# Shared expert as eight items of three rounded products, 16-bit table compares, and five of eight Fourier residues

## Chip, core and metric

The kernel runs on one core of a Trainium2 chip. TensorE (PE, its weight loads are PEld), VectorE (DVE), ScalarE (ACT), GpSimd (POOL) and the queue engine SyncE (SP) each follow a list of instructions of their own and meet at semaphores. The metric is the device time of one execution in microseconds (us); lower is better.

## The reference

One encoder layer on 1024 rows of 1024 values, in float32:

```python
xn = rms_norm(x, g1);  z = xn @ W_in
A = spatial_gating(gelu(z[:, :1024]))                  # 8 heads
B = real(fft2(z[:, 1024:].reshape(1024, 8, 64), axes=(0, 2), norm='ortho'))
h = x + concat(rms_norm(A), rms_norm(B)) @ W_out
hn = rms_norm(h, g2)
eidx, w = route(hn)                                    # 8 of 64 experts a row
routed = sum over the row's experts of w * ((silu(hn @ Wg) * (hn @ Wu)) @ Wd)
shared = (silu(hn @ Sg) * (hn @ Su)) @ Sd              # 256 inner columns
y = rms_norm(h + routed + shared, gf)
```

## The kernel before

The rows are worked in eight chunks of 128. The program is written out by hand, engine by engine, and no scheduler moves anything; the order of the code is the order on the engine. The stages that matter here are these, with the times of the profiled execution.

**Fourier stage (176 to 232 us).** The DFT over 1024 positions is split by the residue `s0` of the output position modulo 8. A round multiplies in float32 by the channel table (`chan`, L575: four products of 256 columns for residues 0 and 4, eight for the others), ACT and DVE move the two halves to `V`, two float32 products of 512 columns by the position table follow (`posn`, L587), ACT squares, POOL takes the root, DVE writes the normed rows `yb` (L1179), and PE turns them (`turn_b`, L596) for ACT to store into `T` in steps of 8 columns (L922). In each round ACT and DVE also split one eighth of `W_out` into a rounded high part and a rest (L931, L1185).

**`W_out` stage (232 to 336 us).** For each chunk PE runs 48 products (`w_o`, L624), turns the normed rows of the chunk ahead (`turn_hn`) and multiplies the one before that by the router (`router`, L641). The products are three rounded ones for each float32 one: high by high, high by rest, rest by high. DVE picks the experts of a chunk (`route`).

**Shared expert and tables (336 to 460 us).** `s_gate_up` (L659) multiplies the shared gate and up weights by `T` in float32, eight groups of eight products of 512 columns, and `s_down` (L669) does the down product in eight chunks of four. Between them DVE builds the tables that say which rows belong to which item of 128 rows: small dependent steps (`step` waits for each), then for every chunk 8 `mark` and 8 `pick` compares (`slot_marks`, L1358 and L1360) that PE multiplies (`table`, L676). From the sum DVE makes `idx_all`, and POOL gathers the rows of the first items. DVE adds the shared result to `h` (`y0`, L1446), SP stores it as the first copy of `y`; the second copy was zeroed early.

**The items (460 to 1290 us).** 93 items of 128 rows. For each PE turns the gathered rows (L473), does gate and up as 24 rounded products (L739), turns the gated rows (L761) and does down as 12 (L753). ACT and DVE split each expert's weights in place; SP loads them up to two experts ahead (`load_gu`, `load_dn`). POOL adds the results into the two copies of `y` by turns. The last items and the final norm end at 1349.6 us.

Of the kernel before, what the change touches and what calls it, by code (L numbers as in the profile page):

```python
# [23 lines left out]
P = 128  # L24
D = 1024
# [34 lines left out]
R8 = 0.5 ** 0.5  # L60


def build(nc, x, g1, w_in, ln_g, ln_b, wsT, bsT, ga, gb, w_out, g2, w_router, rbias, wg, wu, wd,
          sg, su, sd, dft_pos, dft_ch, gf, out, hn_d, y_d):
    ctx = ExitStack()
    with ctx:
# [43 lines left out]
        sgu_w = place("sgu_w", [P, 2, KD, F], F32, W_AT + 32 * KB)  # L110
        u_sb = place("u_sb", [P, NC, DA], F32, U_AT)
# [7 lines left out]
        hsT = place("hsT", [P, KF, S], F32, S_AT)  # L119
        dpos = place("dpos", [P, 2, 8, P], F32, D_AT)  # L120
        sd_w = place("sd_w", [P, KF, D], F32, D_AT)
        g1_row = place("g1_row", [P, D], F32, R_AT)
# [4 lines left out]
        pick = [place("pick0", [P, 2, TOPK, P], F16, R_AT), place("pick1", [P, 2, TOPK, P], F16, R_AT + 6 * KB + 256)]  # L127
        rt_a = place("rt_a", [P, NC, NE], F32, R_AT + 4 * KB)
        mark = place("mark", [P, 4, TOPK, TAB], F16, W_AT)
# [10 lines left out]
        s_tmp = place("s_tmp", [P, 2, 512], F32, W_AT + 24 * KB)  # L140
# [21 lines left out]
        item8 = place("item8", [P, NC, TOPK], F32, M_AT + 512)  # L162
        place8 = place("place8", [P, NC, TOPK], F32, M_AT + 768)
# [59 lines left out]
        def sem(name):  # L223
# [4 lines left out]
        s_wi = [sem(f"w_in_uv_in{k}") for k in range(KD)]  # L228
        s_g1, s_wib, s_small, s_dft = sem("g1_in"), sem("w_in_b_in"), sem("small_in"), sem("dft_in")
        s_wo_in, s_sh_in, s_sd_in, s_gf = sem("w_out_in"), sem("shared_in"), sem("shared_down_in"), sem("gf_in")  # L230
# [18 lines left out]
        s_woh, s_wol, s_ch, s_cl = (sem(n) for n in ("w_out_high", "w_out_rest", "cat_high", "cat_rest"))  # L249
# [3 lines left out]
            "shared_gu", "shared_silu", "shared_h", "shared_down", "y0_ready", "dump_zeroed"))  # L253
        s_yst = [sem("y0_stored_low"), sem("y0_stored_high")]
# [4 lines left out]
        s_gates, s_gst, s_zst = sem("gates_ready"), sem("gates_stored"), sem("second_copy_zeroed")  # L259
# [27 lines left out]
        y2_flat = y_d[ROWS:2 * ROWS, :].rearrange("(p r) (a f) -> p (r a) f", p=P, f=P)  # L287
        dump_flat = y_d[S:ROWS, :].rearrange("p (a f) -> p a f", f=P)
        spread = lambda ap, n: ap.rearrange("(a n) -> a n", a=1).to_broadcast([P, n])
# [41 lines left out]
        def _(sp):  # L331
# [27 lines left out]
            sp.dma_start(y2_flat, zero[:, None, :].to_broadcast([P, (ROWS // P) * KD, P])).then_inc(s_zst, 16)  # L359
# [10 lines left out]
            sp.wait_ge(s_v, 8)  # L370
            sp.dma_start(sgu_w[:, 0, :, :], sg.rearrange("(p k) f -> p k f", k=KD)).then_inc(s_sh_in, 16)
            sp.dma_start(sgu_w[:, 1, :, :], su.rearrange("(p k) f -> p k f", k=KD)).then_inc(s_sh_in, 16)
            sp.wait_ge(s_y, 8)
            sp.dma_start(sd_w[:, :, :], sd.rearrange("(k p) d -> p k d", p=P)).then_inc(s_sd_in, 16)
# [13 lines left out]
            sp.sem_inc(s_rg, 1)  # L388

# [23 lines left out]
            gu_landed(0, 1)  # L413
            dn_landed(1, 1)

            def store_y0(c):
                sp.wait_ge(s_y0, c + 1)
                sp.dma_start(yv[c], xh[:, c, :]).then_inc(s_yst[c // 4], 16)

            store_y0(0)  # L420
            store_y0(1)
            load_next_gu(2, 1)
            for c in range(2, NC):
                store_y0(c)
# [44 lines left out]
        def _(pe):  # L469
# [47 lines left out]
            def z_b(g):  # L517
                th, et = g // 4, g % 4
                if g == 0:
                    pe.wait_ge(s_wib, 16)  # L520
# [30 lines left out]
            for c in range(NC):  # L551
# [3 lines left out]
                for k in range(4):  # L555
# [4 lines left out]
            terms = {0: [(0, 0)], 4: [(1, 0)], 1: [(2, 0), (3, 2)], 7: [(2, 0), (3, 1)], 2: [(4, 0), (5, 2)],  # L560
                     6: [(4, 0), (5, 1)], 3: [(6, 0), (7, 1)], 5: [(6, 0), (7, 2)]}

            def chan(s0):
                if s0 < 2:

                    pe.wait_ge(s_ze, 8)
                    pe.wait_ge(s_bf, BUTTERFLY)
                    pe.wait_ge(s_dft, 32)
# [10 lines left out]
            def posn(s0):  # L579
                pe.wait_ge(s_va, s0 + 1)  # L580
                pe.wait_ge(s_vd, s0 + 1)
                if s0 < 2:
                    pe.wait_ge(s_tae, NC)
                else:
                    pe.wait_ge(s_yb, s0 - 1)
# [5 lines left out]
            def turn_b(s0):  # L591
                pe.wait_ge(s_yb, s0 + 1)
                if s0 >= 2:
                    pe.wait_ge(s_tbe, s0 - 1)
                for k in range(4):
                    tr = pe.transpose(ps[6 + s0 % 2][:, k * P:(k + 1) * P], yb[:, s0, k * P:(k + 1) * P], ident[:, :])  # L596
                tr.then_inc(s_tb, 1)

            for s0 in range(NC + 2):
                if s0 < NC:  # L600
                    chan(s0)
                if 1 <= s0 <= NC:
                    posn(s0 - 1)
                if s0 >= 2:
                    turn_b(s0 - 2)
# [39 lines left out]
            for c in range(NC + 2):  # L645
                if c < NC:
                    w_o(c)
                if 1 <= c <= NC:
# [3 lines left out]


            def s_gate_up(q, j):
                th, ft = q // 2, q % 2
                if q >= 2 and j == 0:
                    pe.wait_ge(s_hm, q - 1)
                for k in range(KD):
                    mm = pe.matmul(ps[2 * (q % 2) + j][:, :], sgu_w[:, j, k, ft * P:(ft + 1) * P],  # L659
                                   T[:, k, th * 512:(th + 1) * 512], start=(k == 0), stop=(k == KD - 1))  # L660
                if j == 1:
                    mm.then_inc(s_q, 1)

            def s_down(c):
                if c >= 2:
                    pe.wait_ge(s_y0, c - 1)
                for half, bank in enumerate(((0, 4), (6, 7))[c % 2]):
                    for k in range(KF):
                        mm = pe.matmul(ps[bank][:, :], hsT[:, k, c * P:(c + 1) * P],  # L669
                                       sd_w[:, k, half * 512:(half + 1) * 512], start=(k == 0), stop=(k == KF - 1))  # L670
                mm.then_inc(s_sdn, 1)

            def table(c):
                pe.wait_ge(s_pick, c + 1)
                for k in range(TOPK):
                    mm = pe.matmul(ps[5][:, 0:TAB], pick[c // 2 % 2][:, c % 2, k, :], mark[:, c % 4, k, :],  # L676
                                   start=(c == 0 and k == 0), stop=(c == NC - 1 and k == TOPK - 1))
                mm.then_inc(s_table, 1)

            pe.wait_ge(s_sh_in, 32)  # L680
            pe.wait_ge(s_hx, 2 * NC)
            pe.wait_ge(s_t3a, NC)
            pe.wait_ge(s_t3d, NC)
            s_gate_up(0, 0)

            pe.wait_ge(s_mask, 1)
            pe.wait_ge(s_sc, NC)
            flat = mask[:, :, :].rearrange("p c e -> p (c e)")
# [1036 lines left out]
```

## Time and profile before

| | us |
|---|---|
| median of 3 runs | 1352.02 (1351.67 to 1352.15) |
| profiled execution | 1351.28 |
| its span | 1349.6 |
| PE busy in the span | 1308.5 |
| DVE / ACT / POOL busy | 867.9 / 742.2 / 466.4 |
| 16 DMA engines, mean rate | 250 GB/s |

The span runs from the first to the last instruction of the profiled execution; 1.7 us lie around it. Busy time says how long an engine held an instruction. The chain of waits, followed back from the last instruction, says what set the end.

### The profile page before, as it was taken

The numbers are of one execution on the slowest core, as the hardware profiler recorded it, in microseconds if no ns is written. First come the engines' busy times: TensorE is split into PE (matmuls) and PEld (weight loads), VectorE is DVE, ScalarE is ACT, GpSimd is POOL, SyncE is SP. The second block draws the span as 40 slices with busy tenths as digits, with TensorE's granted clock in tenths as the row PEclk, the third lists the DMA queues.
The fourth block names the chain that finished last, engine by engine and source line by source line (L and its number), as shares of the span: only waits on it lengthen the run. The fifth ranks groups of instructions, "written<-read, shape, count | busy, mean of one in ns | idle before, by whom it ended". The sixth has DMA issues, their size and how long they took to land.

```text
span 1349.6 us, 26810 instructions
## 1 busy us (share of the span) xinstructions
PE 1308.5 (97%) x6030; PEld 1030.8 (76%) x6032; DVE 867.9 (64%) x1333; ACT 742.2 (55%) x1044; POOL 466.4 (35%) x608
## 2 busy tenths in 40 slices
PE   6999988999999999999999999999999999999996
PEld 5885465888544788888888888888888888888885
DVE  5430544254585668677777677776777686767767
ACT  5320235121102567676777677767777677767763
POOL 2431301000002244444444444444444444444463
PEclk9999988999899999999999999999999999999999
DMA  9604032010044699999999999999999999999989
GB/s 346 188 20 168 0 124 94 32 40 39 24 188 134 235 333 335 338 324 296 335 333 322 324 329 335 333 319 326 340 335 315 331 335 344 321 303 332 341 249 261
DMA packets 88307, 338.03 MB, mean 250 GB/s; under 512 B 12496, under 2 KB 23760, under 8 KB 71504
## 3 DMA queue, kind: packets, MB, share of 16 engines
q1 hardware_dynamic: 60912, 251.58, 48.7%
q0 software_dynamic: 27360, 86.01, 26.3%
q8 instruction: 18, 0.29, 0.1%
q14 instruction: 17, 0.14, 0.0%
HBM read 288.99 MB, written 65.27 MB: 262 GB/s over the span
## 4 chain that ended last, share of the span: by engine, by line
PE 92%; DVE 2%; DMA 2%; issue 1%; POOL 1%; ACT 1%; DVEq 0%; POOLq 0%; ACTq 0%; SPq 0%
PE ps L739 37%; PE ps_out L753 18%; PE ps L473 7%; PE ps L624 7%; PE ps L490 7%; PE ps L659 4%; PE ps L526 4%; PE ps L575 2%; PE ps L761 1%; PE ps_out L641 1%; DMA yb_in<-y_rows_dram 1%; PE ps L669 1%; PE ps_out L669 1%; PE ps L587 1%; DVE ya_in L1481 1%
## 5 line engine op out<-in xcount | busy, mean ns | idle before, releaser
L739 PE MATMUL ps<-w_gu,xTh 128*128 x1488 | 467.7, 395 | 1.1 <-DVE xTl L1390 1.0
L1219 DVE TENSOR_TENSOR w_gu<-raw_gu,w_gu (+1 forms) x256 | 296.7, 1220 | 69.6 <-ACT w_gu L974 69.6
L739 PEld LDWEIGHTS ps<-w_gu,xTh 128*128 128x128 f32 x1488 | 273.1, 188 | 54.4 <-issue 2.1
L739 PE MATMUL ps<-w_gu,xTl 128*128 x744 | 291.1, 391 | 0.0
L974 ACT ACTIVATE w_gu<-raw_gu (+1 forms) x256 | 249.9, 1048 | 0.7 <-issue 0.7
L753 PE MATMUL ps_out<-w_dn,hTh 128*128 x744 | 242.2, 407 | 0.0
L1609 POOL DMA_INDIRECT y_rows_dram<-ob,idxs x90 | 146.6, 1629 | 143.6 <-ACT ob L995 137.4
L1226 DVE TENSOR_TENSOR w_dn<-raw_dn,w_dn (+1 forms) x128 | 151.4, 1224 | 21.2 <-ACT w_dn L978 19.2
L739 PEld LDWEIGHTS ps<-w_gu,xTl 128*128 128x128 f32 x744 | 139.6, 188 | 28.9
L753 PEld LDWEIGHTS ps_out<-w_dn,hTh 128*128 128x128 f32 x744 | 133.1, 189 | 25.3 <-issue 0.2
L753 PE MATMUL ps_out<-w_dn,hTl 128*128 x372 | 145.9, 392 | 0.0
L1593 POOL COPY gate<-Xg 128x1 f32 x93 | 47.6, 512 | 278.7 <-PE ps L473 176.2
L989 ACT ACTIVATE xTh<-ps 128x512 fp32r<-128x512 f32 x186 | 101.1, 595 | 59.5 <-PE ps L473 59.5
L1390 DVE TENSOR_TENSOR xTl<-ps,xTh 128x512 fp32r<-128x512 f32 x186 | 119.4, 684 | 18.4 <-ACT xTh L989 18.4
L978 ACT ACTIVATE w_dn<-raw_dn (+1 forms) x128 | 128.5, 1054 | 2.4 <-SPq L411 0.5
L1583 POOL DMA_INDIRECT Xg<-hn_rows_dram,idxg x94 | 100.9, 1073 | 76.5 <-POOL idxg L1580 74.4
L984 ACT ACTIVATE hs<-ps 128x256 f32<-128x256 f32 x93 | 35.7, 384 | 154.3 <-PE ps L739 154.3
L1383 DVE SCALAR_TENSOR_TENSOR hh<-hs,gate,ps 128x256 f32<-128x256 f32 x93 | 44.3, 477 | 106.5 <-ACT hs L984 106.5
L473 PEld LDWEIGHTS ps<-ident,Xg 128*128 128x128 f32 x744 | 97.1, 190 | 8.1 <-issue 0.5
L1531 POOL TENSOR_SCALAR rs<-ms 128x1 f32<-128x1 f32 x40 | 22.2, 554 | 232.2 <-ACT junk L844 231.0
L473 PE MATMUL ps<-ident,Xg 128*128 128x128 f32 x744 | 97.4, 274 | 0.0
L995 ACT ACTIVATE ob<-ps_out 128x1024 f32<-128x1024 f32 x92 | 93.9, 1021 | 0.0
(248 smaller groups left out, 1620.4 us busy)
## 6 DMA issues: line engine op xcount, KB each, us to landing
raw_gu<-in_w_gate SPq DMA_DIRECT2D x64, 1024.0 KB
raw_gu<-in_w_up SPq DMA_DIRECT2D x64, 1024.0 KB
raw_dn<-in_w_down SPq DMA_DIRECT2D x64, 1024.0 KB
y_rows_dram<-zero SPq DMA_DIRECT2D x1, 4608.0 KB, 20.0
x_ring<-in_x SPq DMA_DIRECT2D x8, 512.0 KB, 4.6
w_in_sb<-in_w_in SPq DMA_DIRECT2D x8, 512.0 KB, 10.1
xh<-in_x SPq DMA_DIRECT2D x8, 512.0 KB, 7.3
w_out_sb<-in_w_out SPq DMA_DIRECT2D x1, 4096.0 KB, 12.8
```

The costliest lines, as they stand in the source:

```text
L473: last = pe.transpose(ps[banks[k // 4]][:, (k % 4) * P:(k % 4 + 1) * P], src[:, k:D:KD], ident[:, :])
L490: mm = pe.matmul(ps[2 + 2 * (c % 2) + half][:, :], x_[:, c % 2, k, :], w_, start=(k == 0 and n == 0), stop=(k == KD - 1 and n == 2))
L739: mm = pe.matmul(ps[3][:, :], x_[:, k, :], w_gu[:, bass.ds(at, 1), part, :, k, :], start=(k == 0 and part == 0 and x_ is xTh), stop=(k == ...
L753: mm = pe.matmul(ps[6 + half][:, :], h_[:, k, :], w_dn[:, bass.ds(at, 1), part, k, half * 512:(half + 1) * 512], start=(k == 0 and part == ...
L974: act.activation(gu_part(w_gu[:, :, 0, :, :, :], at, m), gu_part(raw_gu, at, m), ACT.Copy).then_inc(s_hg, 1)
L978: act.activation(w_dn[:, bass.ds(at, 1), 0, k, :], raw_dn[:, bass.ds(at, 1), k, :], ACT.Copy).then_inc(s_hd, 1)
L989: act.activation(xTh[:, half * 4:half * 4 + 4, :], ps[1 + half][:, :].rearrange("p (k t) -> p k t", k=4), ACT.Copy).then_inc(s_xa, 1)
L1219: dv.tensor_tensor(gu_part(w_gu[:, :, 1, :, :, :], at, m), gu_part(raw_gu, at, m), gu_part(w_gu[:, :, 0, :, :, :], at, m).bitcast(F32), AL ...
L1226: dv.tensor_tensor(w_dn[:, bass.ds(at, 1), 1, k, :], raw_dn[:, bass.ds(at, 1), k, :], w_dn[:, bass.ds(at, 1), 0, k, :].bitcast(F32), ALU.s ...
L1390: dv.tensor_tensor(xTl[:, part, :], ps[1 + half][:, :].rearrange("p (k t) -> p k t", k=4), xTh[:, part, :].bitcast(F32), ALU.subtract).the ...
L1583: gp.indirect_dma_start(out=Xg[:, u, :], out_offset=None, in_=hn_d[:, :], in_offset=bass.IndirectOffsetOnAxis(ap=idxg[:, u:u + 1], axis=0) ...
L1609: gp.indirect_dma_start(out=y_d[:, :], out_offset=bass.IndirectOffsetOnAxis(ap=idxs[:, u:u + 1], axis=0), in_=ob[:, u, :], in_offset=None, ...
```

## The change

- *Fourier.* Only residues 0 to 4 go through `chan` and `posn`. Rows of residue 8 - s0 are the mirror of those of s0: the channel order is changed on the host so that a mirrored channel is one of three column blocks, DVE writes the mirrored rows in three pieces (62, 4 and 62 columns of each 128), and PE turns them with a matrix that also reverses the positions (`swap`, a plain float32 product of 128 columns). The split of `W_out` takes two eighths a round.
- *Shared expert.* Eight items of 128 rows, each with 24 rounded products for gate and up, two turns and 12 rounded products for down. ACT and DVE split the shared weights during the `W_out` stage and each chunk of `T` before its item. ACT evacuates each result to `ob`, and SP stores it as the second copy of `y`. The first copy is `h` itself, stored in the `W_out` stage. The zeroing of the second copy and the additions `y0` go.
- *Tables.* Marks and picks of two chunks are one 16-bit compare each on DVE; ACT multiplies the marks by the token number afterwards. In memory the eight choices of a slot now lie side by side, so a table product reads every eighth 16-bit value.
- *Order.* First gate and up loads wait for the first two shared items, first down loads and first gathers for the last shared gate/up product, since these take the memory of the shared weights.

```diff
+            sp.wait_ge(s_yb, NC)
+            sp.wait_ge(s_tb, NC)
+            sp.dma_start(sd_w[:, :, :], sd.rearrange("(k p) d -> p k d", p=P)).then_inc(s_sh_in, 16)
...
+                sp.dma_start(yv[c], xh[:, c, :]).then_inc(s_yst[max(c // 2 - 1, 0)], 16)
...
+            sp.wait_ge(s_q, 2)
             for j in range(2):
-                e = look(sp, 2, j, NE - 1)
-                load_gu(sp, e, 1 - j)
-                load_dn(sp, e, 1 - j)
+                load_gu(sp, look(sp, 2, j, NE - 1), 1 - j)
+
+            def store_shared(c):
+                sp.wait_ge(s_y0, c + 1)
+                sp.dma_start(yv2[c], ob[:, c % 2, :]).then_inc(s_shst[c % 2], 16)
+
+            store_shared(0)
             sp.wait_ge(s_gu_in[1], 32)
             sp.sem_inc(s_rg, 1)
...
+            for c in range(2, 4):
+                store_shared(c)
+            sp.wait_ge(s_q, NC)
+            for j in range(2):
+                load_dn(sp, look(sp, 2, j, NE - 1), 1 - j)
+            store_shared(4)
+            store_shared(5)
             dn_landed(1, 1)
-
...
-            terms = {0: [(0, 0)], 4: [(1, 0)], 1: [(2, 0), (3, 2)], 7: [(2, 0), (3, 1)], 2: [(4, 0), (5, 2)],
-                     6: [(4, 0), (5, 1)], 3: [(6, 0), (7, 1)], 5: [(6, 0), (7, 2)]}
+            terms = {0: [(0, 0)], 4: [(1, 0)], 1: [(2, 0), (3, 2)], 2: [(4, 0), (5, 2)], 3: [(6, 0), (7, 1)]}
...
+                    if s0 <= HALF:
+                        tr = pe.transpose(to, block_, ident[:, :])
+                    else:
+                        tr = pe.matmul(to, block_, swap[:, :], start=True, stop=True)
...
+                for k in [2 * q + r for q in quarters for r in range(2)]:
+                    for n, (x_, w_) in enumerate(((x_high, sgu_high), (x_high, sgu_rest), (x_rest, sgu_high))):
+                        mm = pe.matmul(ps[2 + c % 2][:, :], x_[:, k, :], w_[:, :, k, :],
+                                       start=(k == 0 and n == 0), stop=(k == KD - 1 and n == 2))
+                if 3 in quarters:
+                    mm.then_inc(s_q, 1)
...
+            def shared_down(c):
+                pe.wait_ge(s_hql, c + 1)
+                if c == 0:
+                    pe.wait_ge(s_sgl, 4 + KF)
+                    pe.wait_ge(s_sc, NC)
+                else:
+                    pe.wait_ge(s_y0, c)
+                h_high, h_rest = hq_high[:, c % 3, :, :], hq_rest[:, c % 3, :, :]
+                for half in range(2):
+                    cols_ = slice(half * 512, (half + 1) * 512)
+                    for k in range(KF):
+                        for n, (h_, w_) in enumerate(((h_high, sd_high), (h_high, sd_rest), (h_rest, sd_high))):
+                            mm = pe.matmul(ps[6 + half][:, :], h_[:, k, :], w_[:, k, cols_],
+                                           start=(k == 0 and n == 0), stop=(k == KF - 1 and n == 2))
...
+            shared_gu(0, (0, 1))
+            turn_hn(NC - 1)
+            router(NC - 2)
+            shared_gu(0, (2, 3))
+            router(NC - 1)
+            shared_gu(1, range(4))
+            shared_gu(2, (0, 1))
+            count_products()
+            shared_turn(0)
+            shared_gu(2, (2, 3))
...
+            chunk_products()
+            shared_gu(3, (3,))
+            shared_turn(2)
+            shared_down(0)
+            turn_cols()
+            shared_gu(4, (0, 1))
...
+            two_tables(0)
+            shared_down(2)
+            two_tables(1)
+            shared_gu(6, (0, 1))
+            shared_turn(5)
+            shared_gu(6, (2, 3))
+            two_tables(2)
+            shared_down(3)
+            shared_gu(7, (0, 1))
...
+            shared_down(4)
+            shared_turn(7)
+            shared_down(5)
...
+            def shared_out(c):
+                act.wait_ge(s_sdn, c + 1)
+                if c < 2:
+                    act.wait_ge(s_hst[c], 16 * 4)
+                else:
+                    act.wait_ge(s_shst[c % 2], 16 * (c // 2))
+                act.activation(ob[:, c % 2, :], ps_out[:, :], ACT.Copy).then_inc(s_y0, 1)
+
+            def marks_by_token(pair):
+                act.wait_ge(s_pick, pair + 1)
+                for c in (2 * pair, 2 * pair + 1):
+                    m = mark[:, c % 4, :, :].rearrange("p j k -> p (j k)")
+                    ins = act.activation(m, m, ACT.Copy, scale=token[:, c:c + 1])
+                ins.then_inc(s_mtok, 1)
 
...
+                    if 1 <= r < HALF:
+                        normed(n + 1, low, (r, high))
+                        normed(n + 1, own, (r, own))
+                        normed(n + 1, high, (r, low)).then_inc(s_yb, 1)
...
+            def two_marks(pair):
+
+                if pair >= 2:
+                    dv.wait_ge(s_table, 2 * (pair - 1))
+                both = slice(2 * pair, 2 * pair + 2)
+                at = pair % 2 * 2
+                many((dv.tensor_tensor(mark[:, at:at + 2, :, :], count8[:, None, :, :].to_broadcast([P, 2, TAB, TOPK]),
+                                       item8[:, both, None, :].to_broadcast([P, 2, TAB, TOPK]), ALU.is_equal),
+                      dv.tensor_tensor(pick[pair % 2][:, :, :, :],
+                                       count8[:, None, 1:P + 1, :].to_broadcast([P, 2, P, TOPK]),
+                                       place8[:, both, None, :].to_broadcast([P, 2, P, TOPK]), ALU.is_equal)))
                 dv.sem_inc(s_pick, 1)
...
-            gp.wait_ge(s_q, 4)
+            gp.wait_ge(s_q, NC)
```

Three places show the order. On DVE, just behind the copy of the item table `tab`: chunks 0 and 1 of the tables. `count_92` is `count8`, `item_121` and `place_122` are `item8` and `place8`, `hh_95` is the shared `hh2`. Before:

```order
L1352 CAST tab<-ps_out 3x128 [waits routing_matmul,routing_step]
L1358 TENSOR_SCALAR mark<-count_row,item_111,token 128x136 x8
L1360 TENSOR_SCALAR pick_81<-count_row,place_112 128x128 x8
L1358 TENSOR_SCALAR mark<-count_row,item_111,token 128x136 [waits routing_step]
L1358 TENSOR_SCALAR mark<-count_row,item_111,token 128x136 x7
L1360 TENSOR_SCALAR pick_81<-count_row,place_112 128x128 x8
```

and now:

```order
L1606 TENSOR_TENSOR mark<-count_92,item_121 128x2176 [waits table_rows]
L1608 TENSOR_TENSOR pick_89<-count_92,place_122 128x2048
L1435 TENSOR_TENSOR hh_95<-hs_94,ps 128x256 [waits routing_step,shared_h_tr,shared_silu]
L1606 TENSOR_TENSOR mark<-count_92,item_121 128x2176
L1608 TENSOR_TENSOR pick_90<-count_92,place_122 128x2048
```

32 small compares for two chunks became two large ones, with the work of a shared item between the pairs.

On PE, behind the last `W_out` product, where the rows of the last chunk are turned. Before, the turn and two router products follow each other at once:

```order
L473 MATMUL ps<-ident,rows 128x128 [waits hn_evac_dve,hn_evac_act,hn_rows]
L473 MATMUL ps<-ident,rows 128x128 x7
L641 MATMUL ps_out<-wr_sb,T 128x64 [waits scores_ready,hn_evac_dve,hn_evac_act]
L641 MATMUL ps_out<-wr_sb,T 128x64 x7
L641 MATMUL ps_out<-wr_sb,T 128x64 [waits scores_ready,hn_evac_dve,hn_evac_act]
```

and now the same turn stands behind half of the first shared item:

```order
L698 MATMUL ps<-sgu_high,cat_high 128x512
L698 MATMUL ps<-sgu_rest,cat_high 128x512
L698 MATMUL ps<-sgu_high,cat_rest 128x512
L504 MATMUL ps<-ident,rows 128x128 [waits hn_evac_dve,hn_evac_act,hn_rows]
L504 MATMUL ps<-ident,rows 128x128 x7
L680 MATMUL ps_out<-wr_sb,T 128x64 [waits scores_ready,hn_evac_dve,hn_evac_act]
```

Twelve products of the first item moved ahead of the turn, and the other twelve stand between the last two router products.

On SP, where the weights of the first expert are loaded. Before, all three loads stand together behind the item table:

```order
L321 TENSOR_LOAD tab [waits tables_ready]
L321 ISA x2
L293 ISA
L293 DMA raw_gu<-in_w_gate 128x2048
L294 DMA raw_gu<-in_w_up 128x2048
L297 DMA raw_dn<-in_w_down 128x2x1024
```

and now the down load stands behind four stores of shared results and the last gate/up product:

```order
L414 DMA y_rows_dram<-ob 128x1024 [waits shared_evac]
L344 TENSOR_LOAD tab [waits shared_gu]
L344 ISA x2
L320 ISA
L320 DMA raw_dn<-in_w_down 128x2x1024
```

The gate and up loads keep their place; the down loads moved back to the end of the shared stage.

## Rows read from the trace of the kernel before

**Rows 1.** Shares by stretch: length, busy PE PEld DVE ACT POOL, clock, DMA, GB/s

```profile
232.00:336.00 104.00, 103.67 (x512) 87.93 (x513) 44.99 (x145) 18.60 (x32) 5.53 (x14) 0.98 0.09 36
...
336.00:460.00 124.00, 119.02 (x434) 66.30 (x433) 81.45 (x301) 20.68 (x32) 12.09 (x18) 0.96 0.35 128
...
460.00:1290.00 830.00, 829.13 (x4063) 692.21 (x4064) 603.85 (x720) 593.05 (x808) 358.71 (x443) 1.00 0.99 328
```

**Rows 2.** Chain of waits in time order: start us, us, engine, tile, line, count

```profile
359.40 7.07 PE ps L659 x16
...
417.10 3.43 PE ps_out L669 x8
...
467.33 2.80 PE ps_out L753 x12
...
470.35 5.48 PE ps L739 x24
```

**Rows 3.** Timeline, PE, Fourier stage: start us, us, operation, [idle before <- releaser]

```profile
203.37 1.88 PE L587 MATMUL ps<-V,dpos 128*128 128x512 f32 x4
...
205.09 0.60 PE L596 MATMUL ps_out<-ident,yb 128*128 128x128 f32 x4
...
205.52 3.62 PE L575 MATMUL ps<-dch,U 128*128 128x256 f32 x16
...
208.98 1.88 PE L587 MATMUL ps<-V,dpos 128*128 128x512 f32 x4
...
227.47 1.12 PE L596 MATMUL ps_out<-ident,yb 128*128 128x128 f32 x4 [2.21 <-DVE yb L1179]
...
232.33 0.76 PE L624 MATMUL ps<-w_out_high,cat_high 128*128 128x512 f32 x1 [3.74 <-DVE cat_rest L1193]
```

**Rows 4.** Timeline, DVE, one round of the Fourier stage

```profile
203.08 0.75 DVE L1179 SCALAR_TENSOR_TENSOR yb<-ps,rs,gb_row 128x512 f32<-128x512 f32 x1 [2.70 <-POOL rs L1533]
...
203.96 1.23 DVE L1185 TENSOR_TENSOR w_out_rest<-w_out_sb,w_out_high 128x1024 fp32r<-128x1024 f32 x1
...
205.10 0.68 DVE L1175 COPY V<-ps 128x512 f32<-128x512 f32 x1
```

**Rows 5.** Page, costliest groups: busy us, mean ns of one | idle before

```profile
L1383 DVE SCALAR_TENSOR_TENSOR hh<-hs,gate,ps 128x256 f32<-128x256 f32 x93 | 44.3, 477 | 106.5 <-ACT hs L984 106.5
```

**Rows 6.** Timeline, PE, from the last W_out product to the third item

```profile
341.26 1.16 PE L473 MATMUL ps<-ident,rows 128*128 128x128 f32 x8 [2.28 <-DVE rows L1273]
...
342.26 2.97 PE L641 MATMUL ps_out<-wr_sb,T 128*128 128x64 f32 x16
...
395.56 1.58 PE L676 MATMUL ps<-mark,pick 128*128 128x136 f16 x24
...
459.29 0.44 PE L761 MATMUL ps<-ident,hh 128*128 128x128 f32 x2 [1.56 <-DVE hh L1383]
...
460.74 0.72 PE L739 MATMUL ps<-w_gu,xTh 128*128 x2 [1.01 <-DVE xTl L1390]
```

**Rows 7.** Shares as in Rows 1, from 341 to 353 us

```profile
341.00:353.00 12.00, 11.49 (x45) 9.05 (x46) 10.16 (x68) 2.33 (x4) 0.00 (x0) 0.58 0.11 45
```

**Rows 8.** Timeline, DVE: two-input operations of 64 columns, marks of two chunks

```profile
355.94 0.18 DVE L1287 TENSOR_TENSOR identb<-triI,tri 64x64 bf16<-64x64 bf16 x1 [0.15 <-DVE rt_a L1284]
...
368.31 0.22 DVE L1313 TENSOR_TENSOR key_t<-key_t 64x64 f32<-64x64 f32 x1
...
381.63 1.87 DVE L1358 TENSOR_SCALAR mark<-count_row,item,token 128x136 f16<-128x136 f16 x8
...
384.97 1.89 DVE L1358 TENSOR_SCALAR mark<-count_row,item,token 128x136 f16<-128x136 f16 x8 [0.16 <-DVE pick L1360]
```

**Rows 9.** Timeline, ACT: 512 values written in steps, and without

```profile
222.70 1.09 ACT L922 ACTIVATE T<-ps_out 128x512 f32<-128x512 f32 x1
...
342.46 0.60 ACT L957 ACTIVATE T<-ps 128x512 f32<-128x512 f32 x1 [2.94 <-PE ps L473]
```

**Rows 10.** DMA issues, 410 to 440 us: count, median us to landing

```profile
Xg<-hn_rows_dram,idxg POOLq DMA_INDIRECT x4, 5.6
```

More of the change, by code:

```diff
@@ new lines, in table, with two_tables, count_products @@
+            def table(c):
+                pe.wait_ge(s_mtok, c // 2 + 1)
+                for k in range(TOPK):
+                    mm = pe.matmul(ps[5][:, 0:TAB], pick[c // 2 % 2][:, c % 2, :, k], mark[:, c % 4, :, k],
+                                   start=(c == 0 and k == 0), stop=(c == NC - 1 and k == TOPK - 1))
+                mm.then_inc(s_table, 1)
+            def two_tables(pair):
+                table(2 * pair)
+                table(2 * pair + 1)
+            def count_products():
+                pe.wait_ge(s_mask, 1)
+                pe.wait_ge(s_t3a, NC)
+                pe.wait_ge(s_t3d, NC)
+                for c in range(NC):
+                    mm = pe.matmul(ps[0][0:NE, 0:1], mask[:, c, :], ones[:, 0:1], start=(c == 0), stop=(c == NC - 1))
+                mm.then_inc(s_pm, 1)
+                flat = mask[:, :, :].rearrange("p c e -> p (c e)")
+                pe.matmul(ps[4][:, :], tri[:, :], flat, start=True, stop=True)
+                for d in range(1, NC):
+                    mm = pe.matmul(ps[4][:, d * NE:], ones[:, :], flat[:, 0:(NC - d) * NE], start=False, stop=True,
+                                   skip_group_check=True)
@@ L649, in _, with turn_cols @@
+            def turn_cols():
+                pe.wait_ge(s_cols, 1)
+                pe.matmul(ps[5][0:3, 344:344 + P], cols[:, 0:3], ident[:, :], start=True, stop=True).then_inc(s_pm, 1)
+            for c in range(NC):
+                w_o(c)
+                if c >= 1:
                     turn_hn(c - 1)
@@ L651, in _ @@
                     router(c - 2)
[L654 to L688, printed above, removed]
-            pe.matmul(ps[4][:, :], tri[:, :], flat, start=True, stop=True)
-            for d in range(1, NC):
-                mm = pe.matmul(ps[4][:, d * NE:], ones[:, :], flat[:, 0:(NC - d) * NE], start=False, stop=True,
-                               skip_group_check=True)
@@ L905, in _, with high_w_out @@
                     "p (k t) -> p k t", k=4), ACT.Copy).then_inc(s_tae, 1)
-            for s0 in range(NC + 2):
-                if s0 < NC:
+            def high_w_out(k):
+                if k == 0:
+                    act.wait_ge(s_wo_in, 32)
+                    act.wait_ge(s_ta, NC)
+                    act.wait_ge(s_bf, BUTTERFLY)
+                act.activation(w_out_high[k // 4][:, k % 4, :], w_out_sb[:, k, :], ACT.Copy).then_inc(s_woh, 1)
+            for s0 in range(HALF + 3):
+                if s0 <= HALF:
                     act.wait_ge(s_v, s0 + 1)
@@ L1558, in _ @@
                 rstd(1, c, s_sqa, s_ra)
-            for c in range(NC):
+            make(gp.affine_select(out=swap[:, :], in_=zero[:, :], compare_op=ALU.not_equal, fill=1.0, base=1 - P,
+                                  pattern=[[1, P]], channel_multiplier=1))
+            assert made[0] == CONSTS
+            for c in range(HALF + 1):
                 rstd(2, c, s_sqb, s_rb)
@@ L1683, with channel_order @@
         "w_out", "norm2_g", "w_router", "router_bias", "w_gate", "w_up", "w_down", "ws_gate", "ws_up", "ws_down"]
+def channel_order():
+    import numpy as np
+    one = np.arange(1, HD // 2)
+    groups = HD * np.arange(P // HD)[:, None]
+    own = groups + np.array([0, HD // 2])
+    return np.concatenate([(groups + one).ravel(), own.ravel(), (groups + HD - one).ravel()])
 def dft_tables():
```

476 lines of the change are left out of this document (312 added, 164 removed).

## The prediction, made before the changed kernel ran

> **What bounds the kernel now.** I read the shares by stretch first. From 460 us to 1290 us, the items, PE is busy for 829.13 of 830 us at full clock [rows 1]; nothing in the change touches an item's instructions, so this stretch can only begin earlier. From 336 to 460 us PE is busy for 119.02 of 124 us, DVE for 81.45 and ACT for 20.68 [rows 1], so PE sets that stage too. The chain of waits says what PE does there: eight shared gate/up groups of 7.07 us each, eight down chunks of 3.43 us [rows 2]. The same chain has the rounded forms, from the items: 24 gate/up products in 5.48 us, 12 down products in 2.80 us [rows 2]. The timelines then show the two places where PE stands still: before the Fourier rows are ready [rows 3] and at both ends of the shared stage [rows 6].
>
> **Fourier stage.** A two-term round of before takes on PE 3.46 us of channel products (205.52 to 208.98), 1.72 of position products (203.37 to 205.09) and 0.43 of turns (205.09 to 205.52) [rows 3], together 5.61. Residues 0, 1 and 2 keep their order, so PE should reach the end of the third position product, 201.2 (0.43 before the one-term channel product of 1.73 us that ends at 203.37), as before. After that three rounds go, and DVE sets the pace in those that stay, because each now holds a row, its mirror and two splits of W_out. DVE begins the third row at 203.08 [rows 4]. The row is 0.75; the mirror's three pieces have 248, 16 and 248 values. A product of 256 columns takes 0.48 [rows 5], so with their overlap I take 1.1 for the three; two splits of 1.23 make 2.45 [rows 4]. That ends at 207.4, and the copy of V, 0.68 [rows 4], at 208.1. The last position product is then done at 209.9. DVE still has the fourth row with its mirror and splits, until about 212.5; the root for the last row is there by then, and its normed row ends at 213.4. From the start of the last turn to the first W_out product took 4.86 us (227.47 to 232.33 [rows 3]), and this tail stays. First W_out product at about 218.3: **14.0 us** earlier. Bounds: if all that DVE adds were hidden, PE itself (six turns, three of them plain products of twice the length of a turn) would put the last turn at 211.6 and the gain at 15.8; if one more round of 5.61 is lost between DVE, ACT and POOL, 8.4.
>
> **W_out stage.** PE is the bound here too, busy for 103.67 of 104 us beside 44.99 of DVE and 18.60 of ACT [rows 1], so the splits of the shared weights and of the first chunks of T have room there. I cost them at nothing, except in the last chunk: DVE has five splits of 1.23 [rows 4] in a row before it, 6 us, and I estimate that it reaches the last h 0.5 us late; the split of T behind it falls into the wait for the root. This delays the turn of the last chunk by about 0.9 us. If that cover were gone altogether, the 6 us would count.
>
> **Shared stage, PE.** Removed: 8 x 7.07 + 8 x 3.43 = 84.0 us [rows 2]. Added: 8 x 5.48 + 8 x 2.80 = 66.2 [rows 2], and eight pairs of turns at some 0.2, together 67.8. Net **16.2 us** less. Table products stay at 64; 24 of them took 1.4 us [rows 6].
>
> **Shared stage, waits.** Before, PE stood 2.28 us in front of the last chunk's turn [rows 6], and from 341 to 353 us the granted clock was 0.58 of full [rows 7]: between those two times it ran mostly at the lower of its two levels, 1.2 against 2.4 GHz, and lost 0.42 x 12 = 5.0 us. The new order puts 12 products (2.74 us) in front of that turn; of the wait (2.28 and 0.9 more, less 2.74, with handovers) 0.7 is left, and I take the clock to stay up, since a wait of 1.56 us further on [rows 6] was followed by products of full speed. At the start of the items 1.56 and 1.01 us of waits stood on DVE [rows 6], which had to wait there for the last store of h before it split the second expert's weights; the store is now early, and DVE waits for the last shared down product instead. Sum of what can go: 2.28 + 5.0 + 1.56 + 1.01 = 9.9. New waits: 0.7 at the turn; each down product now waits until ACT has emptied ps_out, and the last two follow each other closely, so 2; at the first gathered rows 1; 0.4 before the third item. That is 4. The stage gains 16.2 + 9.9 - 4 = **22 us**.
>
> **Shared stage, the other engines.** DVE loses 8 chunks of tables at 3.34 us (381.63 to 384.97 [rows 8]), 26.7, and gets four pairs of 4,224 values. The rate is unknown: 16-bit operands of 64 columns took 0.18, 32-bit ones 0.22 [rows 8], 0.6 ns less a value, where a value at 32 bits costs about 1.0 ns ((1.23 - 0.48) / 768 [rows 4, 5]). So a pair takes 2.2 to 4.5 us; I take 2.5, nearer to the 16-bit row. Either end is below the 6.7 of before, and PE has 2.8 to 8 us of products between two pairs. Eight splits of T (1.23) and twice eight operations of 256 columns (0.48 [rows 5]) make 17.5, against eight additions that go. ACT gets eight scalings of marks of 1,088 values, by 512 values in 0.60 [rows 9] about 1.2 each, 10 in all, on an engine that was busy for 20.68 of 124 us [rows 1]. The new handover through ACT delays a table by 2.5 us, while PE has a shared item to do.
>
> The Trainium skill, VectorE: DVE Perf Modes, section The perf-mode tier table, puts a 16-bit two-input operation in SBUF at two values a cycle; the small 16-bit row speaks for it, and by that page a pair would take an estimated 2.5 us.
>
> **A rule against it.** Table products now read every eighth 16-bit value. No row shows PE reading so. The nearest shows ACT writing in steps of 32 bytes: 1.09 us against 0.60 [rows 9]. At that ratio the 64 products, 3.8 us now, would cost 3.1 more. I take nothing more, by the nearer row of PE itself: eight turns of rows that PE reads by every eighth 32-bit value went from 341.26 to 342.26 [rows 6], 0.13 each with the clock falling, although it reads them there as weights. The Trainium skill, SBUF — State Buffer, section Door 1: The DMA port swizzle, says that memory lines are 16 bytes and that an access which crosses to a new line pays; each value here lies in a line of its own.
>
> **The rivals.** *First items starve.* POOL now gathers only after the last gate/up product, and the down loads wait for it too, so gathers and 2 MB of weights share the DMA engines. PE has only two down products with a wait and a turn, some 6.8 us, before it needs the first rows; a gather took 5.6 us from issue to landing [rows 10], and POOL has to copy the index first. Price if it lands late: about 6 us, 1322. *Fourier tied to one more round* as above: 5.6 us, 1321.6. *Stepped table reads*: 3.1 us, 1319; that is the page's rule. *The items give it back:* the DMA share is 0.99 there [rows 1]; if weights were as much the limit as PE, an earlier start would be lost again, 1352. Against it: PE misses under 1 us of 830. The loads come forward with the items, too. *Slower:* each shared item is a chain PE, ACT, DVE, PE, ACT, DVE, PE, ACT. If PE waited in each of the eight as it did at 341, 2.28 us and a clock at 0.58 behind it, that is 7.3 us an item, 58 us, and 1374. It decides from 4.5 us an item on. Against it: PE has another item's products at nearly each of these steps.
>
> **How the numbers follow.** Sum: 14.0 + 22 = 36 us. The profiled execution took 1351.28 (span 1349.6 and 1.7 around it), so 1315.3; the median of the runs is 0.7 above it, so **1316**. Forecast 0.60, starving 0.17, one more Fourier round 0.10, stepped reads 0.07, given back 0.03, slower 0.03. Low end: Fourier at 15.8 and hardly any new waits (16.2 + 9.9), 41.9, and two more for waits I have overlooked, 1308. High end: Fourier at 8.4 and only the PE work of 16.2 less 3.1, 21.5 us gained, 1331. 0.2% is about what a measurement can tell from no change: faster 0.94, same 0.03, slower 0.03.
>
> **What would show it.** First W_out product near 218 us; PE in the shared stage without waits over 1.5 us and at full clock; a pair of table compares near 2.5 us; third item's gate/up near 424.7 us (460.7 less 36); items still 9.38 us apart (5.48 + 2.80 and 1.1 of turns). It is wrong if PE waits for a gather, if the clock falls between shared items, or if items grow longer.

## The result, and the profile after

| us | before | forecast | after |
|---|---|---|---|
| median of four runs | 1351.85 | 1316 | **1338.27** (1336.72 to 1339.55) |
| profiled execution | 1351.28 | 1315.3 | 1338.38 (span 1336.7) |
| first `W_out` product | 232.33 [rows 3] | 218.3 | 219.12 |
| third item's gate/up | 460.74 [rows 6] | 424.7 | 446.52 |
| between the two | 228.41 | 206.4 | 227.40 |

The ratio is 0.9902 (95% interval 0.989 to 0.9915): faster by 13.6 us, where 36 was forecast, and outside the range of 1308 to 1331. The table says in which stage the forecast failed. The Fourier stage gave 13.2 of the 14.0 us. The stretch from the first `W_out` product to the third item, which holds the whole shared stage, was to become 22 us shorter and became 1.0 us shorter.

Shares by stretch after, with the columns of [rows 1], each stretch moved to where its stage now lies:

```profile
219.00:323.00 104.00, 103.88 (x512) 88.05 (x513) 52.00 (x151) 25.24 (x39) 5.50 (x14) 0.97 0.19 74
323.00:446.00 123.00, 116.90 (x547) 90.91 (x545) 67.93 (x185) 47.85 (x68) 13.30 (x18) 0.94 0.37 132
446.00:1276.00 830.00, 829.46 (x4060) 692.20 (x4061) 603.09 (x720) 594.52 (x807) 360.75 (x443) 1.00 0.99 328
```

The first and the last are what they were. One round of DVE in the Fourier stage, to set beside [rows 4], has the row with its mirror in 1.66 us and two splits in 2.36, and the last row starts where the forecast had it end (213.4):

```profile
208.68 1.66 DVE L1362 SCALAR_TENSOR_TENSOR yb<-ps,rs,gb_row 128x512 f32<-128x512 f32 x4 [0.16 <-POOL rs L1776]
210.33 2.36 DVE L1388 TENSOR_TENSOR w_out_rest<-w_out_sb,w_out_high 128x1024 fp32r<-128x1024 f32 x2
213.46 0.75 DVE L1362 SCALAR_TENSOR_TENSOR yb<-ps,rs,gb_row 128x512 f32<-128x512 f32 x1 [0.76 <-POOL rs L1776]
```

The middle stretch is 123 us long where it was 124, and PE is still busy for 116.90 of it. DVE lost work as forecast (81.45 to 67.93), ACT got some (20.68 to 47.85). So PE found other work, or its work became longer. The chain of waits of after shows which (start us, us, engine, tile, line, count):

```profile
370.41 2.75 PE ps L698 x12
373.16 4.00 PE ps L731 x16
377.16 2.77 PE ps_out L724 x12
379.92 4.01 PE ps L731 x16
...
389.66 4.00 PE ps L731 x16
...
397.36 2.29 ACT mark L1122 x2
...
399.70 4.15 PE ps L731 x16
403.85 5.03 PE ps L698 x12
...
410.36 9.42 DMA Xg<-hn_rows_dram,idxg
```

Every shared product has the length of the forecast: 12 of gate/up in 2.75, 12 of down in 2.77. The table products (L731) do not: 16 took 4.00 us, 0.25 each, where 24 took 1.4 us before, 0.058 each [rows 6]. Behind the fourth pair 12 gate/up products took 5.03 us, and then the chain goes through the first gather. PE's timeline from there to the third item (start us, us, operation, [idle before <- releaser]):

```profile
399.70 4.15 PE L731 MATMUL ps<-mark,pick 128*128 128x136 f16 x16 [0.35 <-ACT mark L1122]
...
412.84 0.47 PE L724 MATMUL ps_out<-sd_high,hq_high 128*128 128x512 f32 x1 [0.99 <-ACT ob L1116]
...
419.92 1.94 PE L504 MATMUL ps<-ident,Xg 128*128 128x128 f32 x8 [4.09 <-DMA Xg<-hn_rows_dram,idxg]
...
446.52 0.78 PE L833 MATMUL ps<-w_gu,xTh 128*128 x2 [1.01 <-DVE xTl L1647]
```

And the shares in two stretches of after. The first holds the last chunk's turn (now at 328.64 us) and the first half of the shared stage:

```profile
322.00:366.00 44.00, 43.95 (x243) 35.69 (x242) 38.89 (x149) 13.31 (x23) 2.81 (x3) 1.00 0.12 40
403.00:409.00 6.00, 6.00 (x18) 4.71 (x17) 3.26 (x5) 0.81 (x2) 0.00 (x0) 0.53 0.00 0
```

In the first half the granted clock is 1.00; before, it was 0.58 for 12 us behind that turn [rows 7]. That gain came. Behind the fourth table pair it is 0.53, close to the lower of the two levels, and 2.3 us were lost there again.

### The profile page after: what moved, and what is told of

Same layout as the page of the kernel before. It is cut to its first block, busy times and chain, and to the rows that moved or that the text cites. A ratio compares the mean times of both kernels' runs of the same rounds, so it can differ in the third digit from the quotient of the medians.

```text
span 1336.7 us, 26923 instructions
## 1 busy us (share of the span) xinstructions
PE 1294.2 (97%) x6095; PEld 1046.9 (78%) x6096; DVE 858.6 (64%) x1226; ACT 773.7 (58%) x1077; POOL 468.3 (35%) x604
## 4 chain that ended last, share of the span: by engine, by line
PE 91%; DMA 2%; DVE 2%; ACT 1%; issue 1%; POOL 1%; POOLq 0%; ACTq 0%; SPq 0%; DVEq 0%
PE ps L833 37%; PE ps_out L847 18%; PE ps L504 7%; PE ps L663 7%; PE ps L521 7%; PE ps L557 4%; PE ps L698 3%; PE ps L855 1%; PE ps_out L724 1%; PE ps L731 1%; PE ps L605 1%; DMA yb_in<-y_rows_dram 1%; PE ps_out L680 1%; DMA Xg<-hn_rows_dram,idxg 1%; DVE ya_in L1724 1%
```

## The experiments

The theory after this reading: the shared stage lost its gain to table products that read in steps (12.4 us), to a clock that fell behind the last of them (2.3), and to a first gather that lands late (5.8 more than forecast). The rival for the tables was that they are slow for another reason, from the larger compares on DVE or the scaling on ACT beside them. Stages of different kernels are compared below by the length from the first `W_out` product to the third item's gate/up (228.41 before, 227.40 after), because the first of the two comes between 217.48 and 220.04 us in the profiles of kernels that do the same up to there.

**The Fourier part alone.** The kernel before with five residues, mirrored rows and two splits a round, and nothing else of the change.

> The kernel before with the Fourier part of the change alone: five residues, mirrored rows, two splits of W_out a round. The first W_out product should come 13 to 14 us earlier (near 219 in place of 232.33), and since PE is the bound of the stages behind it, the whole gain should stay: 1338 to 1339. Rival: something behind it does not move forward with it (weights or picks of experts that wait for loads or DVE), and less than 12 us are left: over 1340.

Measured 1338.04 us, ratio 0.9905 (0.9888 to 0.9922). PE's timeline, the last turn and the first `W_out` product:

```profile
213.73 0.66 PE L607 MATMUL ps_out<-ident,yb 128*128 128x128 f32 x4 [2.36 <-DVE yb L1189]
218.13 0.77 PE L638 MATMUL ps<-w_out_high,cat_high 128*128 128x512 f32 x1 [3.74 <-DVE cat_rest L1223]
```

The Fourier part is worth 13.5 us: the first `W_out` product comes 14.2 us earlier here, and the gain stays. It is also the whole gain of the change: 1338.04 with it alone, 1338.27 with everything. From the first `W_out` product to the third item it takes 226.74 us, against 227.40 in the changed kernel: the new shared stage and tables together were worth nothing.

**Contiguous tables.** Marks and picks in the order choice, slot, so that a product reads neighbouring values.

```diff
-mark = place("mark", [P, 4, TAB, TOPK], F16, W_AT + 2176)
+mark = place("mark", [P, 4, TOPK, TAB], F16, W_AT + 2176)
...
-    mm = pe.matmul(ps[5][:, 0:TAB], pick[c // 2 % 2][:, c % 2, :, k], mark[:, c % 4, :, k],
+    mm = pe.matmul(ps[5][:, 0:TAB], pick[c // 2 % 2][:, c % 2, k, :], mark[:, c % 4, k, :],
...
-    ... item8[:, both, None, :].to_broadcast([P, 2, TAB, TOPK]) ...
+    ... item8[:, both, :, None].to_broadcast([P, 2, TOPK, TAB]) ...
...
```

> The changed kernel with marks and picks laid out so that a table product reads 136 (and 128) neighbouring 16-bit values; the compares then take the item or place as an operand with an inner step of zero. Theory, stepped reads: each pair of table chunks (16 products) falls from 4.0 us on PE to about 0.95, as 24 products took 1.4 us before the change; four pairs give back 12.2 us, so 1326 us; 2 us more if the fall of the clock behind the fourth pair (12 products in 5.03 us at 403.85) belongs to them too, 1324. Rival: the products are slow for another reason (the larger compares on DVE and the scaling on ACT run beside them); then the pairs stay at 4.0 and the time at 1338. If DVE takes longer over the inner step of zero (5 us a pair in place of 2.5), PE has products that cover it.

Measured 1325.42 us, 0.9803 (0.9787 to 0.9819); 214.58 us from the first `W_out` product to the third item. PE's timeline, the first table pair, the fourth, and the first gathered rows:

```profile
372.52 1.12 PE L731 MATMUL ps<-mark,pick 128*128 128x136 f16 x16
...
391.21 1.12 PE L731 MATMUL ps<-mark,pick 128*128 128x136 f16 x16 [1.24 <-ACT mark L1122]
...
407.61 1.94 PE L504 MATMUL ps<-ident,Xg 128*128 128x128 f32 x8 [5.53 <-DMA Xg<-hn_rows_dram,idxg]
```

A pair is back at 0.96 us (1.12 with the last product's own end), and the products behind the fourth took 2.83 us. Those are 12.2 and 2.2 us, and the down chunk behind the gathered rows gave 0.8 (3.76 in place of 4.59); the gather's wait took 1.4 back, since tables that are done sooner do not move it, and the wait for the fourth marks 0.9. The compares paid for the layout instead, but for those 0.9 us out of PE's sight. Groups by line (busy us, mean ns), with contiguous tables:

```profile
L1606 DVE TENSOR_TENSOR mark<-count,item 128x2176 f16<-128x2176 f16 x4 | 9.7, 2414 | 0.0
L1608 DVE TENSOR_TENSOR pick<-count,place 128x2048 f16<-128x2048 f16 x4 | 9.1, 2281 | 0.0
```

2.41 us for a mark of two chunks, where the changed kernel takes 1.28: 1.11 ns a value against 0.59, now that one operand has an inner step of zero. The Trainium skill, VectorE: DVE Perf Modes, section What auto-detection actually checks, gives two values a cycle only if every tensor is 16-bit with a step of one; the two rates agree with it.

**Which operand pays.** Only the marks, which TensorE streams, or only the picks, its weights, contiguous; DVE writes that one tile in steps.

```diff
-dv.tensor_tensor(mark[:, at:at + 2, :, :], count8...
+dv.tensor_tensor(mark[:, at:at + 2, :, :].rearrange("p c k j -> p c j k"), count8...
```

> Only the marks, the operand that TensorE streams, lie side by side; picks, its weights, keep the step of eight. Theory, the streamed operand pays: a pair falls from 4.0 us to 1 to 2.4 (weight loads of 0.147 us each stay), 6 to 12 us gained, 1326 to 1332. Rival, the weights pay: the pair stays at 4.0, 1338.

> The reverse: only the picks, the weights, lie side by side; the marks that are streamed keep the step of eight. Theory, the streamed operand pays: the pair stays near 4.0 us and the time near 1338, with weight loads at 0.10 in place of 0.147 us. Rival, the weights pay: 1 us a pair and 1326.

Both took 1352.1 us (1.0001, 0.9991 to 1.001), so as times both forecasts missed: a compare that writes every 136th (128th) value took 9.9 (9.4) us, 4.6 ns a value, and DVE became the bound. The question they still answer. Groups of table products and weight loads and of the slow compare, marks contiguous:

```profile
L1606 DVE TENSOR_TENSOR mark<-count,item 128x2176 f16<-128x2176 f16 x4 | 39.6, 9908 | 0.0
L731 PE MATMUL ps<-mark,pick 128*128 128x136 f16 x64 | 6.6, 276 | 4.9 <-ACT mark L1122 4.9
L731 PEld LDWEIGHTS ps<-mark,pick 128*128 128x128 f16 x64 | 5.8, 156 | 6.6 <-ACT mark L1122 5.6 <-issue 1.0
```

and picks contiguous:

```profile
L731 PE MATMUL ps<-mark,pick 128*128 128x136 f16 x64 | 16.1, 420 | 3.1 <-ACT mark L1122 3.1
```

With contiguous marks a pair took 1.22 to 1.29 us at full clock (two others 2.03 at a granted clock of 0.50), with contiguous picks alone 4.03. The streamed operand pays nearly all of it; the weights cost 0.1 to 0.2 us a pair.

The stepped pair also shows that TensorE's clock is not what holds it. PE's timeline with contiguous picks, third and fourth pair:

```profile
401.36 4.03 PE L731 MATMUL ps<-mark,pick 128*128 128x136 f16 x16
...
413.31 4.03 PE L731 MATMUL ps<-mark,pick 128*128 128x136 f16 x16 [1.30 <-ACT mark L1122]
```

The granted clock was 1.00 in the third (401.4 to 405.2 us) and 0.50 in nearly all of the fourth (414.3 to 417.2 us), and both took the same time.

**How large the steps are.** Two, or four, choices of a slot side by side: steps of 4 or 8 bytes. The compares' last dimension then has two or four neighbouring values.

```diff
-mark = place("mark", [P, 4, TAB, TOPK], F16, W_AT + 2176)
+mark = place("mark", [P, 4, TOPK // 2, TAB, 2], F16, W_AT + 2176)
...
-    ... mark[:, c % 4, :, k], ...
+    ... mark[:, c % 4, k // 2, :, k % 2], ...
...
```

> The changed kernel with another layout of marks and picks: two choices of a slot side by side, so that a table product reads every second 16-bit value (steps of 4 bytes) in place of every eighth (16 bytes, 4.0 us a pair of chunks) or every one (0.95). The compares are made for one chunk at a time, four to a pair. Theory, the price follows the lines of 16 bytes that a product touches: with four values to a line a pair takes about 1, at most 1.2 us, and the time is 1326 to 1328. Rival, any step costs the same: 4.0 us and 1338. The compares read a last dimension of two neighbouring values and should stay near 2.5 us a pair, not the 4.7 of an inner step of zero.

> The same with four choices side by side, steps of 8 bytes. Theory, price by lines touched: two values to a line, a pair at 2.0 us (half of 4.0), 1330. Rival, any step costs the same: 4.0 us, 1338. Second rival, only steps of a line or more pay: 0.95 us and 1326.

Measured 1328.68 and 1327.83 us, 0.7 above and 2.2 below what was expected. The chain of waits, first pair with steps of 4 bytes:

```profile
376.65 1.00 PE ps L731 x16
```

and with steps of 8 bytes:

```profile
372.87 2.02 PE ps L731 x16
```

| step | us a pair | 16-byte lines a product touches | ns a line |
|---|---|---|---|
| 2 bytes | 0.96 | 17 | 3.5 |
| 4 | 1.00 | 34 | 1.84 |
| 8 | 2.02 | 68 | 1.86 |
| 16 | 4.00 | 136 | 1.84 |

From 4 bytes on the time doubles with the step. A line is counted as the 16 bytes of the Trainium skill, SBUF — State Buffer, section Door 1: The DMA port swizzle; by lines the three stepped layouts have one price, 1.84 to 1.86 ns, as the theory said, and the contiguous one takes the 0.06 us a product of before. Steps of 4 bytes are no test of that price, since it gives 0.063 us a product where a contiguous one takes 0.060 anyway; the steps of 8 and 16 bytes are. With steps of 4 bytes the compares stayed fast too (0.72 us for 1,088 values). So DVE and ACT did nearly the same work beside these products as in the changed kernel, and the rival is out. That kernel's time is above the one with contiguous tables because of something else: PE stood 1.56 us in front of a router product at 336 us, where the profile shows nothing that it waited for, and the clock fell there (0.77 from 338 to 344 us). The cause of that wait is open.

Both stepped kernels have the changed kernel's wait of 0.35 us in front of the fourth pair, and they show what the step did to the clock behind it. Chain of waits, the fourth pair and the 12 gate/up products behind it, with steps of 8 bytes:

```profile
393.43 2.17 PE ps L731 x16
395.59 2.76 PE ps L698 x12
```

With steps of 4 bytes the 12 products took 2.82 us, with 16 bytes 5.03.

**The gather ahead of the down loads.** In the changed kernel, SP starts the two down loads (2 MB) just before POOL starts the first gather.

```diff
             sp.wait_ge(s_q, NC)
-            for j in range(2):
-                load_dn(sp, look(sp, 2, j, NE - 1), 1 - j)
             store_shared(4)
             store_shared(5)
+            for j in range(2):
+                load_dn(sp, look(sp, 2, j, NE - 1), 1 - j)
```

> The changed kernel with the first two down loads (2 MB) behind the stores of the fifth and sixth shared result on SP's queue, so that the first gather goes ahead of them. Theory, the gather shares the DMA engines with the down loads: it lands about 5.6 us after its issue in place of 9.4, the wait of 4.09 us on PE falls below 1, and the products behind it run at full speed (the shared down chunk 2.8 in place of 4.59 us): 5 to 6.5 us gained, 1332. Rival, the gather is late by itself: the wait stays at 4 us and the time at 1338. Second rival, the down weights are then late instead: PE waits for their split before the first down product, and the gain is lost again.

Measured 1334.57 us, 0.9867 (0.9851 to 0.9883). PE's timeline, first gathered rows:

```profile
416.38 1.12 PE L504 MATMUL ps<-ident,Xg 128*128 128x128 f32 x8 [0.44 <-DMA Xg<-hn_rows_dram,idxg]
```

and the chain of waits behind them:

```profile
418.13 8.24 DMA raw_dn<-in_w_down
...
426.43 1.07 ACT w_dn L1133
...
428.66 1.22 DVE w_dn L1453
429.88 0.39 DVE hh L1640
```

The wait fell from 4.09 to 0.44 us, and the clock held (1.12 us for the turns in place of 1.94). Then the second rival came true: the down weights landed at 426.4, DVE split them ahead of the first item's gated rows, and of the 5 to 6.5 us expected 3.7 were left. The gate/up group that was held up there, 7.35 us long at the lower clock, is the second item's; the next expectation calls it the third's.

With contiguous tables, one down load behind the fifth store and one behind the sixth:

> The kernel with contiguous marks and picks (1325.4 us), and in it the first down load behind the store of the fifth shared result and the second behind that of the sixth, so that the first gather goes ahead of both and only 1 MB follows it at once. Theory, the gather shares the DMA engines with the down loads: the wait for it, 5.53 us there, falls below 2, and the products behind it run at full speed (the shared down chunk 2.8 in place of 3.76): 4 to 5.5 us gained, 1320 to 1321. Rival: the down weights are late instead, as they were when both were loaded behind the sixth result's place (landed 8.24 us after their issue, the third item's gate/up 7.35 in place of 5.5 us at the lower clock), and 2 us or less are left: 1323 to 1325.

Measured 1321.87 us, 211.10 to the third item: 3.5 us less than with contiguous tables alone. The gather landed 6.49 us after its issue in place of 9.90 (9.42 in the changed kernel). The wait was 2.16, not below 2, and the products behind it still ran slowly (3.99 us for 12), so the gain fell short of 4.

**The last gate/up group earlier**, ahead of the fourth down chunk and the last table pair, alone and with the gather first, both on contiguous tables. PE's list is shown; ACT and DVE take the last marks and the last shared item in the order that this needs:

```diff
             two_tables(2)
+            shared_gu(7, range(4))
             shared_down(3)
-            shared_gu(7, (0, 1))
-            shared_turn(6)
             two_tables(3)
-            shared_gu(7, (2, 3))
+            shared_turn(6)
             shared_down(4)
```

> The kernel with contiguous marks and picks, and in it the last shared gate/up group ahead of the fourth shared down chunk and of the last pair of table chunks; the down loads stay ahead of the gather. PE then has one down chunk more (2.8 us) between the last gate/up product, for which gather and down loads wait, and the first gathered rows, and the marks of the last pair have one group more to come. Theory, the gather is late because it can only start then and PE has too little left to do: the wait of 5.53 us falls by about 2.8, the one of 1.24 us at the last pair goes: 3 to 4 us gained, 1321 to 1322. Rival: the last tables and the index become the late ones, the gather starts no earlier than before, and the time stays at 1325.

> Both of the last two edits. If the wait for the gather is lead time plus contention, both together take all of it: no wait over 1 us on PE before the first item and full clock, 6 to 8 us less than with contiguous tables alone, 1318 to 1319. If the down weights are what is late then, 1321 to 1323.

Alone: 1323.46 us, 213.60 to the third item, 1.0 less, where 3 to 4 were expected. The wait in front of the fourth pair went, but the gather's fell only from 5.53 to 4.70: the last gate/up product now ends at 388.9 us, and the gather starts at 394.72, behind the last table pair (392.6) and the index. Both: **1319.68 us**, 0.9762 (0.9746 to 0.9779), 208.36 to the third item, 6.2 less. Chain of waits with both:

```profile
397.95 6.28 DMA Xg<-hn_rows_dram,idxg
...
404.37 1.13 PE ps L504 x8
405.50 2.76 PE ps_out L724 x12
408.26 5.45 PE ps L832 x24
...
417.39 1.04 ACT ob L1115
418.44 5.08 DMA y_rows_dram<-ob
```

Wait 1.14, clock up behind it (12 products in 2.76). Lead time and contention each held part of the wait, and only both together gave back the clock.

**POOL's wait for the stores**, the last two rows of that chain, moved to its first addition:

> The kernel with contiguous tables, the last shared gate/up group early and the gather ahead of the down loads (1319.7 us), and in it POOL's waits for the stores of h and of the shared result only ahead of its first addition to y, no longer ahead of the gate column of the second item. Theory: the chain store of the last shared result, POOL, gate column, gated rows of the second item holds the third item's gate/up back, so the wait of 1.0 us in front of it and its slower first products go: 1 to 1.5 us gained, 1318.3. Rival: the gated rows wait on DVE behind four splits of weights anyway, and the time stays at 1319.7.

Measured 1318.88 us (1317.64 to 1319.86), 207.99 to the third item. POOL's gate column came some 10 us sooner, yet PE's wait of 1.0 us stayed: the gated rows stand on DVE behind four splits. The rival was right; the 0.4 us are within what runs differ by.

| from first `W_out` product to third item | us |
|---|---|
| before | 228.41 |
| changed kernel | 227.40 |
| contiguous tables | 214.58 |
| and gather first, gate/up earlier | 208.36 |
| and store wait later | 207.99 |
| forecast | 206.4 |

## Why the prediction was wrong

- **Fourier stage: right.** 13.2 us against 14.0, 13.5 alone. The fourth round began 0.4 us later than forecast, and the root of the last row, which I had as ready, was not: DVE was free at 212.7 us and stood 0.76 us for it. The mirror took 0.9 us, a little under the 1.1 taken, the tail from the last turn 4.86 as before.
- **`W_out` stage: right.** 103.88 of 104 us busy, and the 7 us more on DVE cost nothing. The turn of the last chunk came with no wait at all.
- **PE work and clock of the first half: right.** 2.75 and 2.77 us for 12 products, clock 1.00 where it was 0.58.
- **Stepped table reads: the step that failed, 12.4 us.** The sum left the table products at their old 3.8 us; they took 16.2. I had the rule, as a rival at 0.07, priced it at 3.1 us from ACT's steps of 32 bytes, and put nothing in the sum because turns of rows showed TensorE reading stepped weights at full speed [rows 6]. That row was of the wrong operand. Weights and streamed values are not read at the same price: here 0.2 against 3 us a pair. The page's rule was the better guide, with a limit. The Trainium skill, SBUF — State Buffer, section Door 1: The DMA port swizzle, asks for two hits to a 16-byte line for full bandwidth, while in these runs two values to a line cost double (2.02 us), and four were needed (1.00).
- **The clock behind the fourth pair, 2.3 us: not foreseen.** It went with the tables' step: behind the same wait of 0.35 us, shorter pairs left it at 1.00.
- **First items starve: the rival, at 0.17, came in as well, 5.8 us beyond the 1 us of the sum** (wait 4.09, turns 1.94 in place of 1.05, the down chunk behind it 4.59 in place of 2.77). The price of 6 and the mechanism, gathers and 2 MB of down weights on the same DMA engines, were right: without them ahead the gather took 5.7 to 6.5 us in place of 9.0 to 9.9. I gave it too little: with POOL's start (1.5 us from the last gate/up product to the issue) a flight of 5.6 us [rows 10] is only 0.3 us more than PE's 6.8 us of work, and I took that flight for the likely one, although SP's order puts the 2 MB ahead of it.
- **Start of the third item, 1.2 us.** The second and third gate/up groups lie 11.0 us apart, not 9.4, where 0.4 was forecast; DVE's four splits stand ahead of the gated rows.

With the Fourier stage's 0.8 these make 22.5 of the 23.1 us between forecast and measurement. Small waits that I had put in did not come (at the turn, and one of the two between down chunks). Against them, items and tail took 891.9 us in place of 890.5. In the profiles of the other changed kernels they took 891.4 to 893.0, with the Fourier part alone 892.8, so the shared stage does not explain it; its cause is open. With the two causes removed the stage came to 208 us of the 206.4 forecast: the sum of products was sound, and two rivals that could be true together were treated as if only one could.

## What to carry to other kernels

Price a new memory layout for each reader by the operand that it feeds: a row of stepped weights says nothing about stepped streamed values, and a layout that halves the compares on an engine with room can make the products four times as long on the one that bounds. Where a change moves a load and a gather to the same release, put the one that the bounding engine needs first at the front of its queue, and count its start as well as its flight. When two rivals do not exclude each other, the range has to hold their sum.

## What the runs showed of the hardware

- TensorE streaming 136 16-bit values: 0.060 us with neighbouring values, 0.063 in steps of 4 bytes, 0.126 of 8, 0.250 of 16. A weight load of 128 x 128 went from 0.098 to 0.147 us with steps of 16 bytes, mostly beside the products.
- VectorE, two 16-bit operands: 0.59 ns a value, 1.11 with an inner step of zero on one of them, 4.6 when it writes every 136th or 128th value.
- The stepped reads do not follow TensorE's clock: a pair of 16-byte steps took 4.03 us at a granted clock of 1.00 and of 0.50 (contiguous picks), where a pair with contiguous marks took 1.22 and 2.03.
- In the changed kernel the granted clock fell inside the fourth table pair, from 1.00 up to 401.7 us to 0.50 from 402.7. Of the eight pairs of 4 us in this kernel and the one with contiguous picks, it fell at the three that stood behind a wait (0.35, 1.84 and 1.30 us), not at the five that followed other products at once. Behind a wait of 1.24 us a pair of 1.12 left it at 1.00, but with contiguous marks it was at 0.50 in the pairs behind waits of 3.61 and 1.30 us, so steps are not the only way to it.
